# Splitting the own tokens' weights in high and low halves and multiplying them in three passes, with larger rings for the last weights

## The chip, the cores and the metric

The program runs on the eight cores of one Trainium2 chip, two dies of four cores, with no exchange between cores. Every core does the same list of instructions on its own share of the tokens; the time of a run is that of the slowest core, in device microseconds (us). Engines: PE is TensorE (PEld its weight load), DVE is VectorE, ACT is ScalarE, POOL is GpSimd, SP is SyncE, which here only issues DMAs.

## What is computed

One layer of a decoder trunk, for 1024 prompt tokens and eight samples of eight tokens each, all in float32. Cut to what matters here:

```python
x = x + 0.5 * swiglu(rmsnorm(x, g_ffn1), w1_gate, w1_up, w1_down)
z = rmsnorm(x, g_mix) @ w_in      # mLSTM q,k,v,i,f,o | attention q,k,v | two branch gates
y_m = (mlstm heads, normalised, times gain and sigmoid(o)) @ w_up_m
y_a = (dilated attention over three windows) @ w_up_a
x = x + (sigmoid(gm) * y_m + sigmoid(ga) * y_a) @ w_out
x = x + 0.5 * swiglu(rmsnorm(x, g_ffn2), w2_gate, w2_up, w2_down)
y = rmsnorm(x, g_final)
```

D_MODEL is 1024, D_FF is 2816. Every core needs keys and values of all the tokens, so it does the first SwiGLU and the key and value projections for all 1032 tokens (1024 and its own 8 sample tokens). Queries, gates, the up and output projections and the second SwiGLU it does for its own 136 tokens alone (128 prompt tokens and 8 sample tokens).

## The kernel before, in words

**Stages.** (1) The first SwiGLU: 11 iterations, each over two tiles of 128 of the 2816 inner columns. An iteration is six "pairs" (gate and up, over three token chunks of 344) and 24 "downs", 8 output tiles for each of three chunks, which DVE adds to x (`accumulate`). (2) Units over all tokens: `km` (mLSTM keys), `vm` (values), then `ka` and `va` for three attention groups. (3) Own units: queries `qa` and `qm`, output gate `o`, branch `gate`; the last two kinds are fitted between the pieces of attention and mLSTM as fill. (4) `up` for attention and for mLSTM, `out`. (5) The second SwiGLU, `ffn` and `down`.

**Two ways to multiply.** All products over all tokens are in three passes (`three`, lines 587 to 591): weights and activations are each rounded to float32r (a "high" half), the rest is kept as a "low" half, and PE adds high by high (L589), low activations by high weights (L590) and high activations by low weights (L591). With the values projections the two operands change places (L679 to L681). Own units multiply plain float32 by float32, with one call for each tile of 128 by 128 weights (`own_unit`, L718, matmul at L732); the profile holds two MATMUL records for each such call.

```python
t = OWN_TILE[n] + k
sl, i = divmod(t, 16)
w = own_w[sl % OWN_RING // 2][:, sl % 2, i * P:(i + 1) * P]
mm = pe.matmul(bank(b, OWN), w, operand(k), start=(k == 0), stop=(k == nk - 1))
```

Own units have 880 tiles: 240 for qa, qm, o and gate, 16 for up of attention, 32 for up of mLSTM, 64 for out, 352 for ffn, 176 for down. They lie in 55 slabs of 16 tiles, 1 MB each, which SP loads in a ring of six. The weights of stages 1 and 2 pass through two raw buffers and two pairs of halves; POOL makes both halves (L566, L570), and from the first `vm` slab on ACT makes the high one (L1201).

**Order.** It is written out by hand for each engine and held together by semaphores. In stage 1 PE has banks 0 to 3 for the pairs, two for each pair in turn, and three banks for the downs. The third pair therefore waits for `pair_free`, which DVE raises when it has made the low half of pair 0's activations (L1320). DVE does `raw_lows` (low halves of the normalised x straight from x, L1293), `invert` (1 over the root, L1262), `add_square` (L1287), and `pair`: scale both banks (L1315), multiply by silu (L1318), low half (L1320). ACT makes silu and the high half in between. The downs' additions (L1327) come after the sixth pair. Before attention, DVE's `weight_arguments` (L1453) reads the rows in bank 4 and writes `wT`, which lies where h was, so it waits for the last unit over all tokens; the first attention scores (`att_scores`, L743) overwrite bank 4 and wait for it.

Of the kernel before, what the change touches and what calls it, by code (L numbers as in the profile page):

```python
# [21 lines left out]
P = 128  # L22
# [80 lines left out]
def bank_of(n):  # L103
    return n % 2 if INDEX[("o", 0)] <= n < INDEX[("up", 0, 0)] else n % 4


def slab_of(n):

    u = UNITS[n]
    return {"km": lambda: S_KM + u[2] // 2, "vm": lambda: S_VM + u[1], "ka": lambda: S_A + 2 * u[1],  # L110
            "va": lambda: S_A + 2 * u[1] + 1}[u[0]]()


LAST_OF_SLAB = {slab_of(n): n for n in range(N_ALL)}
# [12 lines left out]
OWN_LAST = {}
for n_ in range(N_ALL, len(UNITS)):
    for t_ in range(OWN_TILE[n_], OWN_TILE[n_] + tiles_of(UNITS[n_])):
        OWN_LAST[t_ // 16] = n_  # L130


# [32 lines left out]
def program(nc, ffn1, mixw, ownw, xT, cols, times, amask, smask, cos_t, sin_t, state, kc_in, vc_in,  # L165
            y_out, c_out, m_out, cs_out, ms_out, k_out, v_out, vs_out):
    ctx = ExitStack()
    with ctx:
# [32 lines left out]
        raw = place("raw", [P, 2, SLAB])  # L201
        whi = place("whi", [P, 2, SLAB], F32R)
        wlo = place("wlo", [P, 2, SLAB], F32R)
# [5 lines left out]
        assert at[0] - TEMP >= 3 * 4096  # L209
# [1652 lines left out]
```

## Time and profile before

| | us |
|---|---|
| median of 3 runs | 1359.95 |
| lowest and highest | 1331.29, 1418.38 |
| the profiled execution | 1343.37 |
| its span, slowest core (core 4) | 1341.5 |
| its spans, all cores | 1298.5 to 1341.5 |

The span runs from the first to the last instruction of a core; the profiled execution's own time is 1.9 us more. Rows of groups give "busy us, mean ns of one, idle before". PE's records overlap, as the start of a matmul does not wait for the end of the one before: the pace is found from a count and a stretch, not from the mean of one. "Clock" is the granted TensorE clock as a share of 2.4 GHz.

### The profile page before, as it was taken

What the parts mean: (1) busy time and instruction counts of PE and PEld (TensorE: products, weight loads), DVE (VectorE), ACT (ScalarE), POOL (GpSimd) and SP (SyncE); (2) the same over time, 40 slices, a digit from 0 to 9 for tenths busy, and PEclk for the clock granted to TensorE, in tenths of its full rate; (3) what the DMA queues carried; (4) which work ended last, traced back from release to release, by engine and by line L of the source; (5) the groups of instructions that cost most, each with busy time, mean ns of one, the idle gap of its engine ahead of it and who ended that gap; (6) DMA issues with size and microseconds to landing.
All of it is one profiled execution on the core that took longest, in us unless ns stands there. A gap on an engine that the chain in (4) does not pass through costs nothing.

```text
span 1341.5 us, 18827 instructions; the slowest of 8 cores (1298.5 to 1341.5 us)
## 1 busy us (share of the span) xinstructions
PE 1276.7 (95%) x8339; PEld 1243.6 (93%) x8339; DVE 455.7 (34%) x824; ACT 218.0 (16%) x487; POOL 335.3 (25%) x110
## 2 busy tenths in 40 slices
PE   5699999999999999999999989999999999999997
PEld 5599999999999999999999979998899988799997
DVE  3843333333332324242424278105543121410001
ACT  4520101010101010101010234221124211210010
POOL 1241424242433334242424535211140000000000
PEclk8799999999999999999999988887898887778899
DMA  9100111101010101111010101010019722256663
GB/s 283 40 32 32 57 38 34 61 32 64 32 64 32 64 32 57 39 35 60 32 64 32 64 33 55 32 64 31 33 53 302 224 95 95 96 189 240 234 246 121
DMA packets 18977, 114.83 MB, mean 86 GB/s; under 512 B 2216, under 2 KB 4648, under 8 KB 5968
## 3 DMA queue, kind: packets, MB, share of 16 engines
q1 hardware_dynamic: 18896, 113.63, 24.9%
q8 instruction: 66, 1.08, 0.3%
q14 instruction: 15, 0.12, 0.0%
HBM read 111.89 MB, written 1.73 MB: 85 GB/s over the span
## 4 chain that ended last, share of the span: by engine, by line
PE 87%; DVE 6%; ACT 3%; POOL 1%; issue 1%; DMA 1%; DVEq 0%; SPq 0%; ACTq 0%; POOLq 0%
PE ps L589 19%; PE ps L591 18%; PE ps L590 18%; PE ps L732 17%; PE ps L679 2%; PE ps L681 2%; PE ps L680 2%; PE ps L757 1%; DVE ps L1315 1%; PE ps L828 1%; DVE h_lo L1293 1%; DMA x<-xT 1%; POOL wlo L570 1%; PE ps L771 1%; DVE ps L1318 1%
## 5 line engine op out<-in xcount | busy, mean ns | idle before, releaser
L589 PE MATMUL ps<-h_hi,whi 128*128 128x344 f32 (+2 forms) x1216 | 398.1, 327 | 27.4 <-DVE wlo L1299 12.6
L590 PE MATMUL ps<-h_lo,whi 128*128 128x344 f32 (+2 forms) x1216 | 395.0, 325 | 0.0
L591 PE MATMUL ps<-h_hi,wlo 128*128 128x344 f32 (+2 forms) x1216 | 394.9, 325 | 0.0
L589 PEld LDWEIGHTS ps<-h_hi,whi 128*128 128x128 f32 x1216 | 235.8, 194 | 29.1 <-issue 24.0
L590 PEld LDWEIGHTS ps<-h_lo,whi 128*128 128x128 f32 x1216 | 235.5, 194 | 0.9 <-issue 0.7
L591 PEld LDWEIGHTS ps<-h_hi,wlo 128*128 128x128 f32 x1216 | 235.7, 194 | 0.0
L566 POOL TENSOR_TENSOR whi<-raw,con 128x2048 fp32r<-128x2048 f32 x31 | 111.9, 3609 | 470.5 <-PE ps L591 470.5
L570 POOL TENSOR_TENSOR wlo<-raw,whi 128x2048 fp32r<-128x2048 f32 (+1 forms) x39 | 179.9, 4612 | 140.9 <-ACT whi L1201 138.5
L1327 DVE SCALAR_TENSOR_TENSOR x<-ps,x 128x344 f32<-128x344 f32 x264 | 133.7, 515 | 98.8 <-PE ps L591 98.7
L1315 DVE TENSOR_TENSOR ps<-ps,rstd 128x688 f32<-128x688 f32 x66 | 58.2, 882 | 301.0 <-PE ps L591 301.0
L589 PE MATMUL ps<-act_hi,whi 128*128 128x344 f32 x432 | 139.1, 322 | 6.9 <-DVE x L1327 6.9
L591 PE MATMUL ps<-act_hi,wlo 128*128 128x344 f32 x432 | 138.7, 321 | 0.0
L590 PE MATMUL ps<-act_lo,whi 128*128 128x344 f32 x432 | 138.1, 320 | 0.0
L1067 ACT ACTIVATE silu<-ps 128x344 f32<-128x344 f32 x66 | 30.2, 458 | 609.0 <-DVE ps L1315 609.0
L732 PE MATMUL ps<-h,own_w 128*128 128x136 f32 x704 | 95.2, 307 | 2.0 <-DVE h L1591 2.0
L732 PEld LDWEIGHTS ps<-h,own_w 128*128 128x128 f32 x704 | 95.1, 217 | 2.2 <-issue 2.2
L589 PEld LDWEIGHTS ps<-act_hi,whi 128*128 128x128 f32 x432 | 81.3, 188 | 9.5 <-DVE x L1327 9.5
L590 PEld LDWEIGHTS ps<-act_lo,whi 128*128 128x128 f32 x432 | 81.4, 188 | 0.0
L591 PEld LDWEIGHTS ps<-act_hi,wlo 128*128 128x128 f32 x432 | 81.2, 188 | 0.0
L679 PE MATMUL ps<-whi,h_hi 128*128 128x256 f32 (+1 forms) x248 | 76.6, 309 | 0.1
L681 PE MATMUL ps<-wlo,h_hi 128*128 128x256 f32 (+1 forms) x248 | 74.6, 301 | 0.0
L680 PE MATMUL ps<-whi,h_lo 128*128 128x256 f32 (+1 forms) x248 | 74.6, 301 | 0.0
(253 smaller groups left out, 1294.5 us busy)
## 6 DMA issues: line engine op xcount, KB each, us to landing
own_w<-ownw SPq DMA_DIRECT2D x55, 1024.0 KB, 5.0
raw<-ffn SPq DMA_DIRECT2D x32, 1024.0 KB, 4.9
raw<-mixw SPq DMA_DIRECT2D x9, 1024.0 KB, 5.1
x<-xT SPq DMA_DIRECT2D x2, 1376.0 KB, 18.7
x<-xT SPq DMA_DIRECT2D x2, 688.0 KB, 8.5
kc<-kc_in SPq DMA_DIRECT2D x1, 1152.0 KB, 17.9
vc<-vc_in SPq DMA_DIRECT2D x1, 1152.0 KB, 21.1
raw<-mixw SPq DMA_DIRECT2D x1, 1056.0 KB, 4.8
```

Source lines behind the costliest of these rows:

```text
L566: pool.tensor_tensor(hi, raw[:, j, 0:w], con[:, C_ONES:C_ONES + 1].to_broadcast([P, w]), ALU.mult).then_inc(hi_split, 1)
L570: pool.tensor_tensor(lo, raw[:, j, 0:w], hi.bitcast(F32), ALU.subtract).then_inc(slab_ready, 1)
L589: pe.matmul(out, w_hi, x_hi, start=start, stop=False)
L590: pe.matmul(out, w_hi, x_lo, start=False, stop=False)
L591: return pe.matmul(out, w_lo, x_hi, start=False, stop=stop)
L679: pe.matmul(out, h_hi[:, k, toks], w_hi[:, cl], start=(k == 0), stop=False)
L680: pe.matmul(out, h_lo[:, k, toks], w_hi[:, cl], start=False, stop=False)
L681: mm = pe.matmul(out, h_hi[:, k, toks], w_lo[:, cl], start=False, stop=(k == KT - 1))
L732: mm = pe.matmul(bank(b, OWN), w, operand(k), start=(k == 0), stop=(k == nk - 1))
L1067: act.activation(silu[:, q % 2, :], bank(2 * (q % 2), CW), ACT.Silu).then_inc(silu_done, 1)
L1315: tt(both, both, rstd[:, c, :].unsqueeze(1).to_broadcast([P, 2, CW]), ALU.mult).then_inc(gates_scaled, 1)
L1327: stt(x[:, c, d, :], bank(4 + v % ACCS, CW), 0.5, x[:, c, d, :], ALU.mult, ALU.add).then_inc(acc_free, 1)
```

## The change

What it does, edit by edit:

- **Own weights in halves.** Each own slab is now split like the others and each own tile is multiplied by `three` (now L685 to L687): 2640 matmuls of 136 columns in place of 880 float32 ones. The activations of the own units (ho, yaT, oT, mg, h2, act2) get a high and a low half too, made by ACT and DVE.
- **Who splits.** ACT makes every high half from the third mixed slab on. The low half is POOL's up to own slab 16 and for slabs 18 and 20, and DVE's for own slab 17, 19 and 21 to 54, in parts of a half (DVE) or a quarter (POOL) of a slab. PE waits for parts.
- **Rings.** From own slab 20 on there are four raw buffers and five pairs of halves; up to there two and two.
- **Order of units.** The 14 units qa, qm and o come between the units over all tokens, two at a time. What follows the last unit over all tokens is now attention. In attention the second fill of each head is one unit, not two.
- **Interleaved accumulations.** In the last pair ahead of the downs DVE does two `accumulate` between its own three steps.
- **Borrowed banks.** Pair 2 of stage 1 uses banks 4 and 5, so it does not wait for pair 0. DVE and not POOL makes slab 1's low half, raw_lows of chunk 1 come ahead of `invert(0)`, and PE has pairs 0 to 3 in order with the norm sums later.
- Smaller: row maxima are added in PSUM and not through `masked`; mg and act2 products stay in PSUM until they are split; more semaphores.

The core of the diff:

```diff
-UNITS = [("km", c, h) for c in range(NC) for h in range(H)]
-UNITS += [("vm", i, t) for i in range(2) for t in range(TILES + 1)]
+UNITS = [("km", c, h) for c in range(NC) for h in range(H)] + own_q[0:2]
+UNITS += [("vm", 0, t) for t in range(TILES + 1)] + own_q[2:4]
+UNITS += [("vm", 1, t) for t in range(TILES + 1)] + own_q[4:6]
+UNITS += [("ka", 0, c, half) for c in range(2) for half in range(2)] + own_m[0:2]
...
+def half_place(s):
+
+    if s >= S_BIG:
+        return (2, 3, 4, 0, 1)[(s - S_BIG) % 5]
+    return s % 2 if s < 2 or s >= S_KM else (s - 1) % 2
...
-                if q >= 2:
+                if q >= 3:
                     pe.wait_ge(pair_free, q - 1)
...
+            def gate_bank(q):
+
+                return 4 if q == 2 else 2 * (q % 2)
...
-            def own_unit(n, operand, ready=None):
+            def own_unit(n, upper, lower, ready=None):
...
-                    w = own_w[sl % OWN_RING // 2][:, sl % 2, i * P:(i + 1) * P]
-                    mm = pe.matmul(bank(b, OWN), w, operand(k), start=(k == 0), stop=(k == nk - 1))
+                    w_hi, w_lo = halves_at(s)
+                    tl = slice(i * P, (i + 1) * P)
+                    mm = three(bank(b, OWN), w_hi[:, tl], w_lo[:, tl], upper(k), lower(k), k == 0, k == nk - 1)
...
-            pair(1, 0, 2)
-            pair(2, 1, 1)
-            pair(3)
+            pair(1, 0, 3)
+            pair(2)
+            pair(3, 1, 1)
...
-            for n in range(N_ALL, INDEX[("o", 0)]):
-                own_unit(n, mixed_operand, (lambda k: (ho_ready, k + 1)) if n == N_ALL else None)
...
-                fill(2)
+                fill(2 if h == H else 1)
...
+            def slab_highs(n):
+
+                for s in HIGH_AFTER.get(n, ()):
...
+                    for i in range(parts(s)):
+                        cl = part(s, i)
+                        act.activation(hi[:, cl], raw_at(s)[:, cl], ACT.Copy).then_inc(late_hi, 1)
...
+                if meanwhile is not None:
+                    accumulate(meanwhile)
                 dve.wait_ge(gates_scaled, q + 1)
...
+            def slab_lows(n, i=None):
...
+                        tt(lo[:, cl], raw_at(s)[:, cl], hi[:, cl].bitcast(F32), ALU.subtract).then_inc(late_lo, 1)
...
+            def second_norm():
+                invert(6)
+                for k in range(KT + 1):
+                    if k < KT:
+                        if k >= 2:
+                            dve.wait_ge(h2_ready, k - 1)
+                        own_scaled(6, k, htmp[:, k % 2, 0:OWN]).then_inc(ht_ready, 1)
+                    if k >= 1:
+                        dve.wait_ge(hhi_ready, 48 + k)
+                        tt(h2_lo[:, k - 1, :], htmp[:, (k - 1) % 2, 0:OWN], h2_hi[:, k - 1, :].bitcast(F32), ALU.subtract).then_inc(h2_ready, 1)
```

On PE, at the end of the units over all tokens, there stood in a row before (L732 are own units qa and qm, L751 and L757 the first attention scores, L828 mLSTM scores):

```order
L681 MATMUL ps<-wlo,h_hi 128x256
L732 MATMUL ps<-ho,own_w_140 128x136 [waits ho_ready,own_in0,dve_free]
L732 MATMUL ps<-ho,own_w_140 128x136 [waits ho_ready] x7
L732 MATMUL ps<-ho,own_w_140 128x136 [waits act_free]
L732 MATMUL ps<-ho,own_w_140 128x136 x7
...
L751 MATMUL ps<-amb,idb 128x416 [waits w_ready,amb_ready,dve_free]
L751 MATMUL ps<-amb,idb 128x416 x2
L757 MATMUL ps<-kaT,qa 128x416 x2
```

and now (L775 to L777 are the last unit over all tokens, L848 and L854 the scores, L925 mLSTM scores, L685 to L687 the first gate unit):

```order
L777 MATMUL ps<-wlo_59,h_hi 128x256
L848 MATMUL ps<-amb,idb 128x416 [waits w_ready,amb_ready,dve_free]
L848 MATMUL ps<-amb,idb 128x416 x2
L854 MATMUL ps<-kaT,qa 128x416 x2
...
L925 MATMUL ps<-qm,kmT 128x128 x7
L685 MATMUL ps<-ho_hi,whi_56 128x136 [waits slab_ready,dve_free,ho_copied]
L686 MATMUL ps<-ho_lo,whi_56 128x136
L687 MATMUL ps<-ho_hi,wlo_58 128x136
```

The ten own units that stood between the last unit over all tokens and the scores, 80 tiles, have moved ahead of it, and one tile is three matmuls now where it was one call.

On DVE, at the end of each iteration of the first SwiGLU, there stood before (L1315, L1318 and L1320 are the three steps of the sixth pair, L1327 the additions of the downs):

```order
L1315 TENSOR_TENSOR ps<-ps,rstd 128x2x344
L1318 TENSOR_TENSOR ps<-silu,ps 128x344
L1320 TENSOR_TENSOR act_lo<-ps,act_hi 128x344
L1327 SCALAR_TENSOR_TENSOR x<-ps,x 128x344 x24
```

and now, the same steps at L1430, L1435, L1439 and L1446:

```order
L1430 TENSOR_TENSOR ps<-ps,rstd 128x2x344
L1446 SCALAR_TENSOR_TENSOR x<-ps,x 128x344
L1435 TENSOR_TENSOR ps<-silu,ps 128x344
L1446 SCALAR_TENSOR_TENSOR x<-ps,x 128x344
L1439 TENSOR_TENSOR act_lo<-ps,act_hi 128x344
L1446 SCALAR_TENSOR_TENSOR x<-ps,x 128x344 x22
```

Two of the 24 additions have moved ahead, to where DVE waited for ACT.

## Rows read from the trace of the kernel before

**Rows 1.** Spans and mean granted clock of three of the cores

```profile
core 0: 1326.8 us, clock 0.932
...
core 4: 1341.5 us, clock 0.930
...
core 7: 1298.5 us, clock 0.975
```

**Rows 2.** The page: busy time by engine, and the chain that ended last

```profile
PE 1276.7 (95%) x8339; PEld 1243.6 (93%) x8339; DVE 455.7 (34%) x824; ACT 218.0 (16%) x487; POOL 335.3 (25%) x110
...
PE 87%; DVE 6%; ACT 3%; POOL 1%; issue 1%; DMA 1%; DVEq 0%; SPq 0%; ACTq 0%; POOLq 0%
```

**Rows 3.** Groups by shape, core 4, whole span: the own units' matmuls

```profile
L732 PE MATMUL ps<-h,own_w 128*128 128x136 f32 x704 | 95.2, 307 | 2.0 <-DVE h L1591 2.0
L732 PE MATMUL ps<-ho,own_w 128*128 128x136 f32 x480 | 63.9, 298 | 0.0
L732 PE MATMUL ps<-act,own_w 128*128 128x136 f32 x352 | 41.9, 279 | 0.0
...
L732 PE MATMUL ps<-mg,own_w 128*128 128x136 f32 x128 | 19.1, 314 | 0.0
...
L732 PE MATMUL ps<-oT,own_w 128*128 128x136 f32 x64 | 9.2, 316 | 1.8 <-DVE oT L1559 1.8
...
L732 PE MATMUL ps<-yaT,own_w 128*128 128x136 f32 x32 | 6.3, 380 | 0.0
```

**Rows 4.** Windows, cores 0 and 4: stretch, engines' busy us, clock, DMA

```profile
core 0: us, PE busy (x) PEld busy (x) DVE busy (x) ACT busy (x) POOL busy (x), PEclk, DMA share, GB/s
1200.00:1250.00 50.00, 50.00 (x434) 50.00 (x433) 3.90 (x13) 3.98 (x14) 0.00 (x0) 1.00 0.89 286
...
core 4: us, PE busy (x) PEld busy (x) DVE busy (x) ACT busy (x) POOL busy (x), PEclk, DMA share, GB/s
250.00:350.00 100.00, 99.24 (x631) 98.95 (x630) 30.81 (x53) 8.84 (x20) 39.65 (x10) 1.00 0.13 44
1200.00:1250.00 50.00, 50.00 (x361) 50.00 (x360) 3.29 (x11) 3.12 (x11) 0.00 (x0) 0.81 0.66 228
```

**Rows 5.** Timeline of the weight loads, at 159 us and at 909 us

```profile
159.33 0.19 PEld L589 LDWEIGHTS ps<-act_hi,whi 128*128 128x128 f32 x1 [1.05 <-DVE x L1327]
159.44 0.19 PEld L590 LDWEIGHTS ps<-act_lo,whi 128*128 128x128 f32 x1
...
908.89 0.19 PEld L691 LDWEIGHTS ps<-lfp,earlier 128*128 128x128 bf16 x5 [2.03 <-DVE lfp L1370]
```

**Rows 6.** The chain in order of time: float32 matmuls of 64 columns

```profile
1049.50 2.18 PE ps L771 x20
...
1115.67 2.60 PE ps L771 x20
```

**Rows 7.** Who waited for whom, PE, longest first

```profile
PE ps L589 <- DVE x L1327: 16.8, 13, 6.5
...
PE ps L589 <- DVE act_lo L1320: 10.4, 1, 10.4
PE ps L589 <- POOL wlo L559: 3.4, 1, 3.4
```

**Rows 8.** Timeline of DVE, 32 to 48 us

```profile
32.06 2.30 DVE L1262 RECIPROCAL rstd<-rstd 128x344 f32<-128x344 f32 x1 [10.99 <-ACT rstd L1035]
34.40 10.50 DVE L1293 SCALAR_TENSOR_TENSOR h_lo<-x,con,h_hi 128x344 fp32r<-128x344 f32 x8
44.82 0.87 DVE L1315 TENSOR_TENSOR ps<-ps,rstd 128x688 f32<-128x688 f32 x1
...
47.33 0.52 DVE L1320 TENSOR_TENSOR act_lo<-ps,act_hi 128x344 fp32r<-128x344 f32 x1 [0.52 <-ACT act_hi L1069]
```

**Rows 9.** Timeline of DVE around the last unit over all tokens

```profile
1010.50 3.48 DVE L1453 TENSOR_TENSOR wT<-ps,own_mask 128x1024 f32<-128x1024 f32 x3 [6.31 <-PE ps L681]
...
1015.76 1.22 DVE L1453 TENSOR_TENSOR wT<-ps,own_mask 128x1024 f32<-128x1024 f32 x1
```

**Rows 10.** Timeline of DVE: the second norm

```profile
1195.14 2.26 DVE L1591 SCALAR_TENSOR_TENSOR h<-xo,con,rstd 128x136 f32<-128x136 f32 x8
```

**Rows 11.** Groups and DMA issues: what one split, and one slab's load, take

```profile
L1201 ACT ACTIVATE whi<-raw 128x2048 fp32r<-128x2048 f32 x7 | 13.4, 1910 | 25.0 <-PE ps L591 25.0
...
L1299 DVE TENSOR_TENSOR wlo<-raw,whi 128x1024 fp32r<-128x1024 f32 x2 | 2.5, 1226 | 1.3 <-ACT whi L1055 1.3
...
L570 POOL TENSOR_TENSOR wlo<-raw,whi 128x2048 fp32r<-128x2048 f32 (+1 forms) x39 | 179.9, 4612 | 140.9 <-ACT whi L1201 138.5
...
own_w<-ownw SPq DMA_DIRECT2D x55, 1024.0 KB, 5.0
```

**Rows 12.** Groups by shape, core 4: ACT and DVE on 136 columns

```profile
L1096 ACT ACTIVATE silu<-ps 128x136 f32<-128x136 f32 x22 | 6.2, 283 | 87.7 <-PE ps L732 87.7
...
L1584 DVE TENSOR_TENSOR act<-ps,silu 128x136 f32<-128x136 f32 x22 | 6.6, 299 | 87.2 <-PE ps L732 87.2
```

More of the change, by code:

```diff
@@ L122, with slabs_of @@
 at_ = 0
-for n_ in range(N_ALL, len(UNITS)):
-    OWN_TILE[n_] = at_
-    at_ += tiles_of(UNITS[n_])
+for n_ in range(len(UNITS)):
+    if UNITS[n_][0] not in OVER:
+        OWN_TILE[n_] = at_
+        at_ += tiles_of(UNITS[n_])
 OWN_SLABS = at_ // 16
[L127 to L130, printed above, removed]
+def slabs_of(n):
+    u = UNITS[n]
+    if u[0] in OVER:
+        return [("mix", {"km": lambda: u[2] // 2, "vm": lambda: 2 + u[1], "ka": lambda: 4 + 2 * u[1],
+                         "va": lambda: 5 + 2 * u[1]}[u[0]]())]
+    return [("own", i) for i in range(OWN_TILE[n] // 16, (OWN_TILE[n] + tiles_of(u) - 1) // 16 + 1)]
@@ new lines, with raw_place @@
+SLABS = [("ffn", s) for s in range(S_KM)]
+LAST_OF_SLAB = {}
+for n_ in range(len(UNITS)):
+    for key_ in slabs_of(n_):
+        if key_ not in SLABS:
+            SLABS.append(key_)
+        LAST_OF_SLAB[SLABS.index(key_)] = n_
+POS = {key: i for i, key in enumerate(SLABS)}
+S_LATE = S_KM + 2
+S_BIG = POS["own", 20]
+S_DVE = POS["own", 17]
+BY_POOL = tuple(range(2, S_DVE)) + (POS["own", 18], POS["own", 20])
+BY_DVE = tuple(s for s in range(S_DVE, len(SLABS)) if s not in BY_POOL)
+def raw_place(s):
+    return (2, 3, 0, 1)[(s - S_BIG) % 4] if s >= S_BIG else s % 2
@@ new lines @@
+HIGH_AFTER = {}
+n_ = 0
+for s_ in range(S_LATE, len(SLABS)):
+    before_ = place_before(s_)
+    fresh_ = {0: ("up", 5, 0), 1: ("up", 7, 0), 2: ("out", 1)}
+    n_ = max(n_, LAST_OF_SLAB[before_] if before_ is not None else INDEX[fresh_[s_ - S_BIG]])
+    HIGH_AFTER.setdefault(n_, []).append(s_)
+LOW_AFTER = {}
+for n_, made_ in HIGH_AFTER.items():
+    for s_ in made_:
+        if s_ in BY_DVE:
+            LOW_AFTER.setdefault(n_ if UNITS[n_][0] == "up" and UNITS[n_][2] == 1 else n_ + (2 if UNITS[n_][0] == "ffn" else 1), []).append(s_)
@@ L200, in program @@
         RING = at[0]
[L201 to L203 removed]
+        raw, whi, wlo = ([place(f"{name}{i}", [P, (SLAB, TILE16)[i]], dt) for i in range(2)]
+                         for name, dt in (("raw", F32), ("whi", F32R), ("wlo", F32R)))
         TEMP = at[0]
@@ new lines, in residual, with own_activation @@
+            def residual(n, factor):
+                d = UNITS[n][1]
+                dve.wait_ge(proj_full, n + 1)
+                stt(xo[:, d, :], bank(bank_of(n), OWN), factor, xo[:, d, :], ALU.mult, ALU.add).then_inc(dve_free, 1)
+            def own_activation(f):
+                n = INDEX[("ffn", f, 1)]
+                b = bank(bank_of(n), OWN)
+                dve.wait_ge(proj_full, n + 1)
+                dve.wait_ge(*emptied(n - 1))
+                tt(b, b, silu[:, f % 2, 0:OWN], ALU.mult).then_inc(act2_made, 1)
@@ L1618, in _ @@
             pair(4)
-            pair(5)
-            for v in range(8, 24):
+            pair(5, 8)
+            for v in range(10, 24):
                 accumulate(v)
@@ L1638, in _ @@
             steps_of(3, 0, 5)
-            pair(Q_LAST + 5)
-            for i in range(8):
+            pair(Q_LAST + 5, v + 8)
+            for i in range(2, 8):
                 accumulate(v + 8 + i)
```

519 lines of the change are left out of this document (306 added, 213 removed).

## The prediction

> **What bounds the kernel now.** I read the spans of the cores first: core 4 ends last at 1341.5 us, core 0 at 1326.8, core 7 at 1298.5, and the order of the spans goes with the granted clock, 0.930 to 0.975 [rows 1]. Then the page: PE is busy for 95% of the span and holds 87% of the chain that ended last; no other engine is above 34% [rows 2]. So what PE has to do, and at what pace, is nearly the whole time, and an edit is worth what it changes of PE's pace or of PE's few waits. The groups by shape give the own units: six groups of L732, in all 704 + 480 + 352 + 128 + 64 + 32 = 1760 records and 95.2 + 63.9 + 41.9 + 19.1 + 9.2 + 6.3 = 235.6 us [rows 3]. That is two records for each of the 880 tiles. The windows give the pace: on core 0 50 us hold 434 records at clock 1.00, 115 ns each, 230 ns a tile; on core 4 in the same stretch 361 at 0.81, 139 ns each, 277 ns a tile [rows 4]. PE never stands still there.
>
> **The change, part 1: three passes of 136 columns.** The question is what one float32r matmul of 136 columns costs, and no row of before has one: all float32r matmuls have 256 columns or more. From above the stream and from below the weight load bound it.
> - The stream: in the first SwiGLU 631 matmuls take 99.24 us, 157 ns each at clock 1.00 [rows 4], nearly all of them with 344 columns; 157 x 136/344 = 62 ns. If only columns counted, a tile would be 3 x 62 = 186 ns against 230, and the change would gain.
> - The load: each of the three passes loads its 128 x 128 weights anew. At 159 us PE had been idle, so nothing holds the loads up but one another: the load of L589 starts at 159.33 and that of L590 at 159.44, 0.11 us later [rows 5]. The same step shows after every such idle place in the trace. That a load is the floor of a matmul with few columns is seen on float32 matmuls of 64 columns: 20 records in 2.18 us, 109 ns each, where the columns alone (64 of 136 of 115 ns) would be 54 ns; at the lower clock 2.60 us, 130 ns each [rows 6]. A bfloat16 load is another thing: five start and end in 0.19 us, the time of one float32r load [rows 5].
>
> I take the load's pace, 110 ns at clock 1.00 and 132 at 0.81: the float32r load is as long as the float32 one. A tile is then 3 x 110 = 330 ns against 230, or 3 x 132 = 396 against 277; both are a factor of 1.43. On a core at clock 1.00 through the own stages it costs 880 x 100 ns = 88 us, on core 4 with its own mix of clocks 235.6 x 0.43 = 101 us. I take **+94 us** for the slowest core, as which core meets the lower clock changes from one execution to another. Bounds: -39 us (880 x 44 ns, stream alone) and +405 us (a float32r pass as dear as a float32 tile, 880 x 460 ns).
>
> The Trainium skill has a rule here (TensorE: Matmul & The Clock Gate, section "Weight-path perf modes — Fast Weight Load (FWL) and DoubleRow"): the fast load is on when there are 128 weights and the input type is not FP32; its table adds that the read is 32 bits at a time, with no win for fp32. By the first half of that a float32r load would be fast and the change would gain (the first rival); by the second it would not. The trace agrees with the second: 0.11 us from load to load at 159 us.
>
> **Part 2: splitting 55 slabs.** One slab feeds PE for 16 x 0.33 = 5.3 us. A slab costs ACT 1.91 us for the high half, then DVE 2 x 1.23 us or POOL 4.61 us for the low one, and a load lands in 5.0 us [rows 11]; each is under 5.3 us, and they work beside each other. DVE and ACT had 3.9 and 4.0 us of work in 50 [rows 4]; now they get some 23 and 18 us more. So the split is hidden as long as the ring leads. It leads by three slabs or more from own slab 22 on. With two places (up, start of out) a slab's high half starts when the slab two before is used up, and the first part is there after 1.91/4 + 4.61/4 = 1.6 us (POOL) or 1.91/2 + 1.23 = 2.2 us (DVE), ahead of the 5.3 us that PE takes for the slab between. At the start of out ACT has three slabs in a row, 5.7 us, and DVE one residual between: a microsecond or two can show. I take **+2 us**, between 0 and 15 (ten of some fourteen two-place slabs late by 1.5 us).
>
> **Part 3: entry to attention.** The ten units that moved stood between the last unit over all tokens and the scores. Behind them DVE did `weight_arguments`, four times 1.2 us, which may start only when that last unit is done: 3.48 us for three from 1010.50, and 1.22 for the fourth [rows 9]. The scores overwrite its bank and wait; nothing on PE stands between now. PE idles 4 x 1.2 = 4.9 us; behind the waiting scores stand mLSTM scores and the first gate units, which could have run. **+5 us**, 0 to 8.
>
> **Part 4: second norm.** Before, DVE wrote eight h in 2.26 us [rows 10]. Now each goes DVE, ACT, DVE, with two in flight: per k two DVE steps of 0.3 us [rows 12], so 4.8 us and a first 0.9 us for the hops, 5.7 us until the last k, against 2.3; PE's own tiles cover some. **+3 us**, 1 to 5. The same three steps for mg and act2 are hidden, a unit of ffn being 2.6 us.
>
> **Part 5: start.** PE waited 10.4 us for pair 0's low half and 3.4 us for POOL's low half of slab 1 [rows 7]. Both waits lose their reason. What is late next: DVE stood idle 10.99 us up to 32.06 and then needed 10.5 us for the low halves of chunk 1 [rows 8]; these move ahead of the reciprocal. After them DVE still has pair 0, pair 1, eight squares' sums, pair 2, chunk 2 and the last sums in a row before the first additions, and pair 3 waits for pair 1. So of 13.8 us I give back a third: **-9 us**, 0 to -13.8.
>
> **Part 6: interleaved additions.** PE waited for L1327 16.8 us in 13 places, the longest 6.5 [rows 7]. The additions it waits for now start 0.9 us into the sixth pair and not after its three steps and ACT's two, about 2 us earlier, so the shorter twelve waits go (16.8 - 6.5 = 10.3 us, of which two are in iterations with other waits: 9) and the long one shrinks by 2. **-11 us**, -7 to -13. That time only counts if PE's next pair does not wait for DVE; DVE has 31 us of work in 100 there [rows 4].
>
> **Sum.** 94 + 2 + 5 + 3 - 9 - 11 = +84 us on the profiled execution's 1343.4 us: **1427 us**, 6% slower. That execution is 17 us (1.2%) below the median shown, 1359.95, whose three runs spread over 1331 to 1418; against the median it is 5% slower. A change of under 2% could hardly be told from none here.
>
> **Rivals.**
> - *Weight loads are hidden or fast.* A pass is 62 ns, the own units gain 39 us, and the sum is -39 + 10 - 20 = -49: 1294 us, faster. For it: bfloat16 loads are that fast [rows 5]. Against: every pair of float32r loads after an idle place. It decides as soon as a load takes under 77 ns, where three passes equal the float32 tile. Chance 0.07.
> - *The high weights are loaded once for two passes.* L589 and L590 use the same weights. Two loads of 110 ns make 220 against 230 ns: -9 us for the 880, 1324 us in all with the other terms, within 2%. Against: in rows 5 both L589 and L590 have a load. Chance 0.05.
> - *Splitting bounds the own stages.* If POOL or DVE's order lets the ring run dry (15 us in place of 2) and the entry to attention costs 8: 1443 us. For it: two places only, POOL's 4.61 us near PE's 5.3. Chance 0.12.
> - *Few float32r columns are streamed slowly.* A pass at the float32 tile's 230 ns gives +405 us: some 1738 us. No row speaks for it; none with under 256 columns excludes it. Chance 0.03.
>
> In sentences apart, as they rest on a page: the Trainium skill (the same page, section "Back-to-back issue gap") gives 81 ns for a stream of loads and matmuls of 128 columns. An estimate from it is 3 x 81 = 243 ns a tile, 11 us more than before in all, which would end near no change; the 109 ns of rows 6 speak against it.
>
> **How the numbers follow.** The forecast has 0.73; with the split rival, slower by over 2% has 0.88. Its own range: the own term 75 to 105 (clock 1.00 nearly throughout on the core that ends last, which saves core 4 some 25 us, up to 0.81), the others -24 to +10, gives 1385 to 1460. The rivals on both sides hold 0.15, so the range is this with the split case and a median some 10 us above the profiled execution: 1385 to 1465. Faster 0.07, same 0.05, slower 0.88.
>
> **What would show it.** In the profile after: 50 us of ffn should hold some 450 MATMUL records of 136 columns at clock 1.00 (110 ns) and 380 at 0.81; PEld busy throughout; no wait of a pair for act_lo at 48 us; x L1446 waits near 2 to 5 us in all; one wait of about 5 us for wT ahead of L848. 800 records or more in 50 us would make the prediction wrong in sign; waits of PE for wlo of over 15 us would make part 2 wrong.

## The result, and the profile after

The changed kernel takes 1617.35 us (median of 4 runs, 1606.61 to 1633.2); the kernel before took 1345.62 us beside it (4 runs, 1329.52 to 1418.38). The ratio is 1.213, with a 95% interval of 1.1971 to 1.2289: slower, by far more than the 1427 us of the forecast and outside its range. Ratios leave out runs that were disturbed by a lower clock on one die; medians below still hold them, which is why some highest values stand apart.

The profiled execution took 1611.04 us. Its cores agree, where those of before did not [rows 1]:

```profile
core 3: 1596.2 us, clock 0.834
...
core 7: 1609.3 us, clock 0.819
```

The page of after, to be held against [rows 2]: busy time, the granted clock in 40 slices, and the chain that ended last.

```profile
PE 1549.2 (96%) x9219; PEld 1518.5 (94%) x9219; DVE 552.2 (34%) x949; ACT 336.7 (21%) x690; POOL 432.8 (27%) x208
...
PEclk9788889999999999999999989878955555555555
...
PE 90%; DVE 5%; ACT 2%; DMA 1%; issue 1%; POOL 1%; SPq 0%; DVEq 0%; ACTq 0%; POOLq 0%
```

PE is busy for 272 us more and still holds nine tenths of the chain. The new thing is the row of clocks: it ends in eleven 5s. From about 1170 us to the end TensorE is granted 0.50 of 2.4 GHz, the lower level of 1.2 GHz, and the other seven cores have 0.50 from 1200 us on too. Windows of core 7, with stretch, busy us and matmul count of PE, and the clock after POOL's column:

```profile
1126.00:1150.00 24.00, 24.00 (x210) 20.77 (x210) 3.99 (x9) 9.73 (x25) 10.35 (x9) 1.00 0.24 88
1157.00:1170.00 13.00, 10.69 (x67) 7.02 (x67) 5.61 (x21) 5.58 (x16) 4.94 (x4) 1.00 0.35 127
1170.00:1184.00 14.00, 12.22 (x59) 11.51 (x57) 6.90 (x18) 5.80 (x6) 0.00 (x0) 0.51 0.00 1
...
1200.00:1300.00 100.00, 92.61 (x431) 91.81 (x430) 35.48 (x60) 32.00 (x55) 10.17 (x7) 0.50 0.32 116
1300.00:1400.00 100.00, 100.00 (x470) 100.00 (x470) 27.73 (x40) 24.60 (x40) 0.00 (x0) 0.50 0.30 105
```

From 1300 us on 470 matmuls take 100 us, 213 ns each and 638 ns a tile, where [rows 4] have 115 ns each and 230 ns a tile. The timeline of PE has the same two paces, first in the gate units, then in ffn:

```profile
1126.76 0.27 PE L686 MATMUL ps<-ho_lo,whi 128*128 128x136 f32 x1
1126.87 0.28 PE L687 MATMUL ps<-ho_hi,wlo 128*128 128x136 f32 x1
...
1320.00 0.41 PE L686 MATMUL ps<-h_lo,whi 128*128 128x136 f32 x1
1320.22 0.41 PE L687 MATMUL ps<-h_hi,wlo 128*128 128x136 f32 x1
1320.43 0.41 PE L685 MATMUL ps<-h_hi,whi 128*128 128x136 f32 x1
```

Starts are 0.11 us apart, then 0.21 to 0.22. The place of the fall, in the same view: behind the gate units, whose last pass starts at 1157.15 us, come the parts for the samples. In them PE's pieces are small and it stands still twice. The own passes behind them have the slow pace from the second on.

```profile
1157.36 4.07 PE L903 MATMUL ps<-vc,spT 128*32 128x256 f32 x18
...
1165.18 2.05 PE L971 MATMUL ps<-vm,kw 128*128 128x129 f32 x16 [0.86 <-DVE kw L1634]
...
1169.12 1.16 PE L985 MATMUL ps<-vm,kw 8*128 8x129 f32 x8 [1.45 <-DVE kw L1644]
1170.21 0.36 PE L685 MATMUL ps<-yaT_hi,whi 128*128 128x136 f32 x1
1170.37 0.41 PE L686 MATMUL ps<-yaT_lo,whi 128*128 128x136 f32 x1
1170.58 0.42 PE L687 MATMUL ps<-yaT_hi,wlo 128*128 128x136 f32 x1
```

Whom PE waited for (us in total, times, longest), in answer to [rows 7]:

```profile
PE ps L685 <- DVE wlo L1414: 11.6, 1, 11.6
PE ps L685 <- DVE x L1446: 10.4, 2, 6.1
PE ps L695 <- DVE ssum L1401: 6.1, 2, 5.6
PE ps L704 <- ACT sq L1111: 5.0, 3, 3.0
PE ps L848 <- DVE wT L1572: 4.9, 1, 4.9
PE ps L685 <- DVE oT_lo L1686: 3.9, 1, 3.9
PE ps L685 <- DVE h_lo L1764: 2.7, 1, 2.7
...
PE ps L685 <- POOL wlo L667: 0.9, 1, 0.9
```

The waits are not the story: the thirteen for x have become two, the one for wT has the forecast 4.9 us, and the splits of the weights hold PE up for 0.9 us in all. The excess is pace. 640 of the 880 tiles (16 + 32 up, 64 out, 352 ffn, 176 down) lie behind 1170 us. At 638 ns a tile they cost 640 x 0.308 = 197 us more than at the forecast's 330 ns (clock 1.00), and 640 x 0.242 = 155 us more than at its 396 ns (0.81). The forecast missed by 1611 - 1427 = 184 us.

### The profile page after: what moved, and what is told of

Same layout as the page of the kernel before. It is cut to its first block, busy times and chain, and to the rows that moved or that the text cites. A ratio compares the mean times of both kernels' runs of the same rounds, so it can differ in the third digit from the quotient of the medians.

```text
span 1609.3 us, 21120 instructions; the slowest of 8 cores (1596.2 to 1609.3 us)
## 1 busy us (share of the span) xinstructions
PE 1549.2 (96%) x9219; PEld 1518.5 (94%) x9219; DVE 552.2 (34%) x949; ACT 336.7 (21%) x690; POOL 432.8 (27%) x208
## 4 chain that ended last, share of the span: by engine, by line
PE 90%; DVE 5%; ACT 2%; DMA 1%; issue 1%; POOL 1%; SPq 0%; DVEq 0%; ACTq 0%; POOLq 0%
PE ps L685 26%; PE ps L687 26%; PE ps L686 26%; PE ps L775 2%; PE ps L777 2%; PE ps L776 2%; PE ps L854 2%; DVE htmp L1385 1%; PE ps L925 1%; DMA raw<-ffn 1%; DVE ssum L1401 1%; PE ps L868 1%; PE ps L704 0%; ACT h_hi L1138 0%; PE ps L936 0%
## 5 line engine op out<-in xcount | busy, mean ns | idle before, releaser
L685 PE MATMUL ps<-h_hi,whi 128*128 128x344 f32 (+3 forms) x1680 | 577.3, 344 | 15.8 <-DVE wlo L1414 11.6
L686 PE MATMUL ps<-h_lo,whi 128*128 128x344 f32 (+3 forms) x1680 | 574.5, 342 | 0.0
L687 PE MATMUL ps<-h_hi,wlo 128*128 128x344 f32 (+3 forms) x1680 | 574.5, 342 | 0.0
L685 PEld LDWEIGHTS ps<-h_hi,whi 128*128 128x128 f32 x1680 | 377.6, 225 | 18.0 <-issue 15.2
L686 PEld LDWEIGHTS ps<-h_lo,whi 128*128 128x128 f32 x1680 | 377.5, 225 | 0.9 <-issue 0.7
L687 PEld LDWEIGHTS ps<-h_hi,wlo 128*128 128x128 f32 x1680 | 377.7, 225 | 0.0
L667 POOL TENSOR_TENSOR wlo<-raw,whi 128x512 fp32r<-128x512 f32 (+2 forms) x139 | 280.2, 2043 | 230.1 <-ACT whi L1199 227.6
L687 PE MATMUL ps<-act_hi,wlo 128*128 128x344 f32 (+1 forms) x608 | 213.1, 351 | 0.0
L685 PE MATMUL ps<-act_hi,whi 128*128 128x344 f32 (+1 forms) x608 | 213.0, 350 | 0.0
L686 PE MATMUL ps<-act_lo,whi 128*128 128x344 f32 (+1 forms) x608 | 212.6, 350 | 0.0
L1446 DVE SCALAR_TENSOR_TENSOR x<-ps,x 128x344 f32<-128x344 f32 x264 | 136.1, 516 | 100.3 <-PE ps L687 99.6
L1430 DVE TENSOR_TENSOR ps<-ps,rstd 128x688 f32<-128x688 f32 x66 | 58.2, 882 | 313.6 <-PE ps L687 313.5
L685 PEld LDWEIGHTS ps<-act_hi,whi 128*128 128x128 f32 x608 | 141.5, 233 | 0.0
L687 PEld LDWEIGHTS ps<-act_hi,wlo 128*128 128x128 f32 x608 | 141.3, 232 | 0.0
L775 PE MATMUL ps<-whi,h_hi 128*128 128x256 f32 (+1 forms) x248 | 72.0, 290 | 0.0
L777 PE MATMUL ps<-wlo,h_hi 128*128 128x256 f32 (+1 forms) x248 | 70.7, 285 | 0.0
```

The costliest lines, as they stand in the source:

```text
L667: pool.tensor_tensor(lo[:, cl], raw_at(s)[:, cl], hi[:, cl].bitcast(F32), ALU.subtract).then_inc(slab_ready, 1)
L685: pe.matmul(out, w_hi, x_hi, start=start, stop=False)
L686: pe.matmul(out, w_hi, x_lo, start=False, stop=False)
L687: return pe.matmul(out, w_lo, x_hi, start=False, stop=stop)
L775: pe.matmul(out, h_hi[:, k, toks], w_hi[:, cl], start=(k == 0), stop=False)
L777: mm = pe.matmul(out, h_hi[:, k, toks], w_lo[:, cl], start=False, stop=(k == KT - 1))
```

## The experiments

Theories. **Clock:** passes of 136 columns per weight load do not bring the granted clock back once it has been lowered ahead of them, so PE stays at 1.2 GHz; the loads alone cost only what was forecast. (The first expectations hold an earlier form, in which narrow passes lower the clock by themselves; e8 and e11 decide between the two.) Rivals: **load** (the lower pace is no matter of the clock's grant but of the three loads, DMA traffic or banks, and stays with other columns), and **splits** (the cost lies in splitting and in the hops between ACT and DVE). Unless said otherwise an edit is made to the changed kernel, in the one line of `own_unit` that multiplies a tile:

```diff
 mm = three(bank(b, OWN), w_hi[:, tl], w_lo[:, tl], upper(k), lower(k), k == 0, k == nk - 1)
```

**e1_two_copies.** The three loads stay, each pass has 272 columns.

```diff
-mm = three(bank(b, OWN), w_hi[:, tl], w_lo[:, tl], upper(k), lower(k), ...)
+two = lambda v: v.unsqueeze(1).to_broadcast([P, 2, OWN])
+out = ps[:, b, 0:2 * OWN].rearrange("p (i t) -> p i t", i=2)
+mm = three(out, w_hi[:, tl], w_lo[:, tl], two(upper(k)), two(lower(k)), ...)
```

> The changed kernel, with every own pass given its 136 columns twice (272 columns, the second copy into unused columns of the same bank, which nothing reads): same loads, same splits, same waits, twice the columns. Clock theory (passes that load 128 weights for 136 columns leave the array so little used that the grant falls to half for the rest of the run): the grant stays near 1.00 or 0.81, a pass takes 124 ns (272 x 0.457), a tile 375 ns and not 640, and the time falls by some 180 us to about 1430 us, although twice the columns are multiplied. Rival, idle time sets the clock off (the 3.9 us wait ahead of up for mLSTM): the grant still falls at about 1165 us, a pass takes 227 ns or more at half clock and the time rises to about 1640 us. Rival, the splits on ACT, DVE and POOL bound the own stages: within 1% of 1611 us.

Measured: 1445.83 us (1441.92 to 1477.28), 1.0901 times before (1.0872 to 1.0931). With twice the columns the kernel is some 170 us quicker than the changed one (timed on another chip; against before, it is 9% slower and not 21%). Its cores have clocks of 0.958 to 0.979, and the window of core 0 that answers to the 470 matmuls in 100 us above has 387 in 50:

```profile
1300.00:1350.00 50.00, 50.00 (x387) 50.00 (x386) 22.17 (x32) 19.71 (x32) 0.00 (x0) 0.93 0.46 167
```

The same loads, splits and buffers, and more work on PE: load and splits as causes of the excess fall. The idle places are the same too, so they alone do not explain it either.

**e2_one_float32.** All splits stay, each tile is one float32 matmul; the low halves are made and not multiplied.

```diff
-mm = three(bank(b, OWN), w_hi[:, tl], w_lo[:, tl], upper(k), lower(k), ...)
+mm = pe.matmul(bank(b, OWN), w_hi[:, tl].bitcast(F32), upper(k).bitcast(F32), ...)
```

> The changed kernel, with one float32 multiplication of the high halves for each own tile in place of the three passes (the low halves are still made, but not multiplied): all splits, rings, orders and waits stay. Clock theory: two records of 115 ns a tile as before the change, clock near 1.00, and the whole returns to the forecast without its own term, 1343 + 10 - 20 = about 1335 us (1310 to 1350). Split rival: it stays above 1450 us, as ACT, DVE and POOL have the same work.

Measured: 1314.82 us (1311.68 to 1319.5), ratio 0.9928 (0.9902 to 0.9955), with clock 1.00 and 434 matmuls in 50 us at 1200 us, which is the pace of core 0 in [rows 4]:

```profile
1200.00:1250.00 50.00, 50.00 (x434) 50.00 (x433) 37.45 (x55) 31.60 (x54) 0.00 (x0) 1.00 0.81 285
```

The clock comes back with the float32 tiles, in the changed kernel's own order and with its idle places. Most of the 20 us under the expected time are the chip: before took 1322.8 us beside it (median of 7), so the kernel gained 8 us where the terms of parts 2 to 6 gave 10.

Against b3_both, timed on the same chip and without the splits and what hangs on them, e2 is 8.5 us slower. That is less than splits, entry to attention and second norm cost, because the clocks differ: from 1200 to 1290 us the cores of b3_both have 0.88 to 0.92 and those of e2 1.00. By PE's waits at full clock the cost is some 18 us: 4.9 for wT, 9.9 for the squares of the second norm (1.1 in b3_both), 4.5 for `oT_lo` (1.8 for oT), 2.7 for `h_lo` (2.0 for h) and 1.5 for mg (0.6). The squares are late because they stand behind slabs on ACT: eight pieces, 5.96 us, lie ahead of the first one.

**b3_both, b1_interleaved, b2_start.** The kernel before with the interleaved additions (part 6), with the borrowed banks and the new order at the start (part 5), and with both. Nothing of the computation changes. Cut to the core (b1, then b2):

```diff
-            def pair(q):
+            def pair(q, meanwhile=None):
...
+                if meanwhile is not None:
+                    accumulate(meanwhile)
```

```diff
+        def gate_bank(q):
+            return 4 if q == 2 else 2 * (q % 2)
...
-                if q >= 2:
+                if q >= 3:
...
+            first_slab_low(2)
+            first_slab_low(3)
```

> The kernel before with the interleaved additions and the borrowed banks (with the new start order and DVE's low half of slab 1), own units in float32 as before. By parts 5 and 6 of the prediction -9 and -11 us: ratio 0.985 (0.978 to 0.995). Rival, DVE's chain takes the waits over: ratio 0.995 to 1.005.

> The kernel before with the interleaved additions alone. Part 6 of the prediction said -11 us (0.9917). The trace of the run with both edits shows PE's short waits for L1327 gone in the steady iterations and 10.5 us in two places left: so -6 to -8 us, ratio 0.994 to 0.996.

> The kernel before with the borrowed banks and the new start order alone. Part 5 said -9 us (0.993); both edits together gave 0.987, so what is left for this one is -9 to -11 us, ratio 0.991 to 0.994. Rival, the two overlap (both let DVE's additions start earlier in iteration 0): each alone gives more than its share and the two ratios multiply to less than 0.985.

Measured: both together 1306.27 us (1305.56 to 1409.78), ratio 0.987 (0.9849 to 0.989). This is 1.3% below before, under 2% but with an interval clear of 1, and far below the changed kernel. Apart: b1 1338.77 us (6 runs), b2 1358.3 us (8 runs), before 1359.81 beside them (11 runs). These two medians come without an interval, so I size the parts from the traces, by DVE's last addition of the first SwiGLU:

```profile
813.56 0.52 DVE L1327 SCALAR_TENSOR_TENSOR x<-ps,x 128x344 f32<-128x344 f32 x1 [0.54 <-PE ps L591]
```

```profile
796.77 0.52 DVE L1329 SCALAR_TENSOR_TENSOR x<-ps,x 128x344 f32<-128x344 f32 x1 [0.43 <-PE ps L586]
```

The first row is before (core 4), the second b3_both (core 3): 16.8 us. Cores that were near clock 1.00 throughout stage 1 end it at 811 to 815 us before, at 807 to 811 with b2, at 795 to 798 with b1 and at 793 to 797 with both. So the interleaved additions are worth about 16 us and the start about 3; both expectations missed (6 to 8 us for b1, 9 to 11 for b2). Of the 16 us, 1.0 us comes from each of the nine iterations in the middle (69.0 us each before, 68.1 with b1, by DVE's last addition), and 4 to 5 from iteration 0. Where the 11 us missing from the start went, the waits of b2_start show:

```profile
PE ps L584 <- DVE x L1325: 22.2, 13, 7.9
...
PE ps L594 <- DVE ssum L1284: 5.1, 2, 4.9
```

Its first "down" starts at 55.56 us, but then PE waits 8.3 us for x (7.9 of it at once) and 4.9 us for the sums of squares, where before had 2.6 and 2.1 in that stretch. So some 9 us come back as waits for DVE, which bounds iteration 0: PE only gets there earlier.

**e3_first_pass_double.** Only the high-by-high pass gets 272 columns.

```diff
+pe.matmul(out, w_hi[:, tl], two, start=(k == 0), stop=False)
+pe.matmul(bank(b, OWN), w_hi[:, tl], lower(k), start=False, stop=False)
+mm = pe.matmul(bank(b, OWN), w_lo[:, tl], upper(k), start=False, stop=(k == nk - 1))
```

> The changed kernel, with the 136 columns given twice in the first of the three passes only: 544 columns for three loads where the change has 408. Clock theory leaves two outcomes: if that is enough use, clock near 1.00 and 111 + 111 + 124 = 346 ns a tile, about 1405 us; if not, half clock and 213 + 213 + 227 = 653 ns, about 1620 us. The idle rival and the split rival say about 1620 us.

Measured: 1599.52 and 1648.7 us. The clock fell as in the changed kernel (0.50 on all cores from 1250 us on), and 462 matmuls (154 tiles, 649 ns each) take 100 us:

```profile
1300.00:1400.00 100.00, 100.00 (x462) 100.00 (x461) 26.87 (x39) 24.10 (x39) 0.00 (x0) 0.50 0.30 102
```

**e7_two_loads.** The reverse: one load less. The high weights are loaded once and multiply the high activations twice over (the product of the low activations is left out), the low weights keep 136 columns.

```diff
+pe.matmul(out, w_hi[:, tl], two, start=(k == 0), stop=False)
+mm = pe.matmul(bank(b, OWN), w_lo[:, tl], upper(k), start=False, stop=(k == nk - 1))
```

> The changed kernel, with two matmuls a tile in place of three: the high weights with 272 columns (the high half of the activations twice; the product with their low half is left out), then the low weights with 136. The same 408 columns a tile as the change, but two loads. If the columns per load decide the grant (204 here, 181 in the run with one double pass, which fell; 272 in the run with two copies, which did not), either outcome is open; if it holds, a tile is 2 loads or 125 + 111 = 236 ns, about as a float32 tile, and the whole 1320 to 1340 us; if it falls to half, 227 + 213 = 440 ns and 1460 to 1480 us.

Measured: 1343.8 us (12 runs), ratio 0.993 (0.9874 to 0.9985), on a chip where before takes 1357.71. The clock comes back: from 1200 to 1250 us it is 1.00 on seven cores and 0.98 on the slowest, core 3:

```profile
1200.00:1250.00 50.00, 50.00 (x415) 50.00 (x415) 35.30 (x52) 29.91 (x51) 0.00 (x0) 0.98 0.67 237
```

**e9_one_pass.** Is it the number of passes? One pass of high by high; both low products are left out.

```diff
-mm = three(bank(b, OWN), w_hi[:, tl], w_lo[:, tl], upper(k), lower(k), ...)
+mm = pe.matmul(bank(b, OWN), w_hi[:, tl], upper(k), ...)
```

> The changed kernel, with the first of the three passes alone (high by high; both other products are left out): 136 columns for each load as in the change, a third of the passes. If the number of columns to a load decides, the grant is 0.50 in the up, out, ffn and down stages here too and a pass takes 213 ns: 1611 - 2 x 213 ns x 640 - 2 x 111 ns x 240 = about 1285 us. If the length of the stages or the number of passes decides, the grant stays up and a pass takes 111 ns: about 1220 us. ACT's 1.9 us and DVE's 2.5 us for a slab of 16 tiles may then show, as PE takes 1.8 us for it at full clock.

Measured: 1294.95 us, one run. A third of the matmuls, and each still has 213 ns at clock 0.50:

```profile
1200.00:1250.00 50.00, 50.00 (x237) 50.00 (x236) 37.49 (x54) 35.12 (x58) 0.00 (x0) 0.50 0.94 310
```

So whether the clock comes back goes with the columns per load, not with the number of passes or PE's total work. Two of three passes are gone, which saves 2 x 213 ns on each of those tiles, and the kernel is no more than about 1% quicker than before, which took 1307.12 us beside it (one run).

**e5_wide_then_narrow and e6_narrow_then_wide.** Is it one level for the whole kernel, or does each stage set its own? e5 has 272 columns up to out and 136 in ffn and down, e6 the other way round.

```diff
+wide = n < INDEX[("ffn", 0, 0)]      # e6: n >= INDEX[("ffn", 0, 0)]
+two = lambda v: v.unsqueeze(1).to_broadcast([P, 2, OWN]) if wide else v
+out = ps[:, b, 0:2 * OWN].rearrange("p (i t) -> p i t", i=2) if wide else bank(b, OWN)
```

> The changed kernel, with the columns given twice in all own units ahead of the second SwiGLU (qa to out), and the plain 136 columns in ffn and down (528 tiles). Theory A, passes of 136 columns lower the grant by themselves: the second SwiGLU is entered near clock 1.00 and falls to 0.50 within its first stretch; 213 ns a pass from there: 1611 minus some 50 us for the stages ahead, about 1560 us. Theory B, the grant only stays where the stage ahead left it: it holds 1.00 and 111 ns a pass, about 1395 us.

> The other way round: 136 columns up to out, twice 136 in ffn and down. Theory A: the grant is 0.50 in up and out as in the changed kernel and comes back to 0.81 or 1.00 soon after the second SwiGLU begins: up and out about 50 us longer than in the run with two copies everywhere (1441 us), about 1490 us. Theory B (once low it stays low): 0.50 to the end, 227 ns a pass, about 1640 us.

Measured: e5 1602.65 and 1705.76 us, over the 1560 of theory A and far from the 1395 of theory B; e6 1466.62 us, near the 1490 of theory A. Windows of e5 (core 7), then of e6 (core 3); ffn begins behind the second norm, which lies before 1240 us in e5 and ends at about 1255 us in e6:

```profile
1200.00:1250.00 50.00, 44.30 (x246) 43.64 (x245) 19.88 (x37) 17.39 (x33) 0.00 (x0) 0.65 0.39 128
1300.00:1350.00 50.00, 50.00 (x236) 50.00 (x236) 13.87 (x20) 12.29 (x20) 0.00 (x0) 0.50 0.34 106
```

```profile
1200.00:1250.00 50.00, 46.86 (x218) 46.34 (x217) 20.42 (x27) 18.70 (x29) 6.95 (x4) 0.50 0.46 168
1250.00:1260.00 10.00, 6.29 (x33) 6.00 (x34) 5.66 (x17) 5.42 (x13) 0.00 (x0) 0.59 0.00 0
1260.00:1300.00 40.00, 40.00 (x323) 40.00 (x322) 18.24 (x28) 16.05 (x27) 0.00 (x0) 1.00 0.44 159
```

Wide passes bring clock 1.00 back within some microseconds (e6: they start at 1254.54 us, and have the fast pace from 1258 us), and narrow ones behind the idle places of the second norm do not in 300 us (e5). Left open: whether narrow passes themselves lower the clock, or only fail to raise it.

**e8_switch_in_ffn.** The switch from 272 to 136 columns in the middle of ffn, where PE doesn't wait.

```diff
+wide = n < INDEX[("ffn", 8, 0)]
```

> The changed kernel, with the columns given twice from the first own unit up to and with ffn 7 (128 of the second SwiGLU's 528 tiles), and 136 columns from ffn 8 on. No wait of PE lies at the switch. If passes of 136 columns lower the grant by themselves: clock 0.81 or 1.00 ahead of the switch at about 1270 us, 0.50 soon behind it, 213 ns a pass, about 1535 us in all. If it was the idle time of the second norm that lowered it in the run that switched there, and narrow passes only fail to raise it: it stays up, 111 ns a pass, about 1410 us.

Measured: 1434.57 us, one run. Core 5 around the switch (between 1250 and 1275 us), and to the end:

```profile
1250.00:1275.00 25.00, 25.00 (x211) 25.00 (x210) 12.49 (x19) 11.31 (x19) 0.00 (x0) 1.00 0.48 169
1275.00:1300.00 25.00, 25.00 (x227) 25.00 (x225) 12.37 (x18) 10.80 (x18) 0.00 (x0) 1.00 0.56 193
1300.00:1400.00 100.00, 100.00 (x898) 100.00 (x896) 41.66 (x56) 36.08 (x55) 0.00 (x0) 1.00 0.39 135
```

898 passes of 136 columns in 100 us, 111 ns each: on core 5 they hold the clock that they are entered with, and narrow passes don't lower it by themselves. Cores 2 and 3 were entered at 0.81 and went to 1.00 by themselves, at about 1355 us. So 0.81 passes off in narrow work; 0.50 did not, behind attention, in any run here. The time is some 25 us over the expected 1410, which is left open.

**e11_switch_and_idle.** e8 and one wait of PE, for a later slab's split, ahead of ffn 12.

```diff
+if n == INDEX[("ffn", 12, 0)]:
+    pe.wait_ge(*split_done(POS["own", 37]))
```

> The run with the switch at ffn 8, with one idle place put in: PE waits at the start of ffn 12 until DVE has split own slab 37, which it would need only 15 tiles x 3 later (an idle time of some 2 to 4 us, no other change). Theory: the grant, 0.81 or 1.00 ahead of it, falls to 0.50 behind it and stays there, 213 ns a pass for the 336 tiles left: 1434 + 336 x 3 x 0.095 = about 1530 us. Rival, idle time of this length does nothing to a stage of narrow passes: 1437 us.

Measured: 1540.82 us, one run. The wait was 2.9 us long, at 1309 us; core 5 before and after it:

```profile
1275.00:1305.00 30.00, 30.00 (x259) 30.00 (x258) 14.86 (x22) 12.98 (x22) 0.00 (x0) 1.00 0.56 195
1315.00:1365.00 50.00, 50.00 (x237) 50.00 (x236) 12.37 (x18) 11.07 (x19) 0.00 (x0) 0.50 0.28 95
```

```profile
PE ps L685 <- issue: 2.9, 1, 2.9
```

All eight cores have this wait of 2.9 us; on each the clock is 1.00 from 1280 to 1290 us and 0.50 from 1312 to 1320, and it stays there. One idle place, and the same code runs at half the pace to the end. The 336 tiles behind it cost 336 x 3 x 0.102 = 103 us more by the two paces. (The times of e8 and e11 differ by 106 us, but they are single runs on two chips, and before takes 1307.12 on one and 1356.21 on the other.) This is the fall of the changed kernel, made on purpose by one wait.

**e10_wide_after_idle.** The forecast's case: only the 128 tiles of up, out and ffn 0 are wide, all others have 136 columns.

```diff
+wide = INDEX[("up", 0, 1)] <= n < INDEX[("ffn", 1, 0)]
```

> The changed kernel, with the columns given twice only in up, out and the first ffn pair (128 of 880 tiles), that is behind PE's waits between attention and the second SwiGLU, and 136 columns everywhere else. Theory: narrow passes hold whichever level they find and idle places lower it, so wide passes behind the idle places are enough: ffn and down at 111 ns (clock 1.00) or 134 ns (0.81) a pass, 1400 to 1430 us, at or under the two-copies run; this is then also the time that the prediction's own sum (1427 us, clock not falling) spoke of. Rival, narrow passes lower the grant after all when the own stages ahead are narrow too: 0.50 in the second SwiGLU, about 1570 us.

Measured: 1446.82, 1585.54, 1424.46 and 1459.11 us, with before at 1356.21 (median of 7); no interval. In the profiled one ffn runs at clock 1.00 on core 0 (450 matmuls in 50 us, 111 ns) and at 0.82 on core 7 (378, 132 ns):

```profile
1250.00:1300.00 50.00, 50.00 (x450) 50.00 (x450) 24.96 (x36) 22.14 (x36) 0.00 (x0) 1.00 0.51 190
```

```profile
1300.00:1350.00 50.00, 50.00 (x378) 50.00 (x378) 21.03 (x31) 18.55 (x32) 0.00 (x0) 0.82 0.50 169
```

These are the forecast's 450 and 380, and its 110 and 132 ns. Without the run at 1585 us the times lie 68 to 103 us over before's median, and the forecast's sum was +84: with the clock kept up it holds. In the run at 1585 us cores 0 to 3 took 1574 to 1584 us at a mean clock of 0.79, and cores 4 to 7 1404 to 1443 us at 0.93 to 0.97. It has no trace, so whether cores 0 to 3 fell to 0.50 in the own stages isn't shown.

## Why the prediction was wrong

The sign was right and the size was not. By its own steps:

- **Part 1, the weight load as floor: right.** It had 110 ns a pass at clock 1.00 and 132 at 0.81. Measured 111 (e8, e10) and 132 (e10). The rivals of a fast and of a shared load fell: the 111 ns are neither 62 nor two loads for three passes. The splits rival fell with its wait, 0.9 us in place of 15 or more. The slow narrow pass came nearest in size, with 230 ns a pass and 1738 us, but by another cause: at clock 1.00 the same pass has 111 ns.
- **Part 1, "or 3 x 132 = 396 against 277": the step that failed.** It took 0.81 as the lowest clock, because before ran its own units between 0.81 and 1.00 [rows 4], and carried that over to another kind of work. The case of 0.50, the lower of the two levels (1.2 GHz), was missing: 213 ns a pass, 638 a tile. Before has idle places ahead of up and in the second norm too, and its clock falls there as well; windows of core 4 behind the samples' parts and in the second norm show the fall and the return:

```profile
1155.00:1160.00 5.00, 5.00 (x27) 4.91 (x26) 2.68 (x10) 2.31 (x4) 0.00 (x0) 0.60 0.00 0
1160.00:1165.00 5.00, 3.25 (x25) 2.95 (x24) 2.27 (x11) 0.00 (x0) 0.00 (x0) 0.81 0.62 203
...
1197.00:1200.00 3.00, 3.00 (x17) 3.00 (x16) 0.40 (x2) 0.28 (x1) 0.00 (x0) 0.55 0.00 0
1200.00:1205.00 5.00, 5.00 (x39) 5.00 (x38) 0.30 (x1) 0.28 (x1) 0.00 (x0) 0.81 0.49 144
```

  Its float32 tiles bring the clock back to 0.81 or 1.00 within some 5 us; e2 shows the same in the changed kernel's own order. Behind an idle place, passes of 136 columns do not: e5, e9 and e11. The own term was +94 us by the forecast. By the two paces it is 640 x 0.638 + 240 x 0.333 = 488 us, against the 235.6 us of [rows 3]: +253 us, 159 more. The other 25 us of the 184 are spread: the first SwiGLU ended at 809.9 us on core 7, only 3.6 us earlier than on core 4 of before and not 20, as its clock was 0.82 from 50 to 200 us (core 3, at 0.97 there, ended it at 792.7); parts 2 to 4 cost some 12 us in waits and not 10; and 7 us I didn't split further.
- **Part 2, splits: right for the waits it named, with gaps beside them.** +2 us forecast; of the own slabs PE waited 0.9 us for POOL's low half in the whole run. What it did not have is the chain for oT, 3.9 us for `oT_lo` against 1.8 us for `oT` before. It had seen that ACT has slabs in a row at the start of out and gave that a microsecond or two; the squares behind them hold PE up for 5.0 us at half clock, and for 9.9 us at full clock (e2).
- **Part 3, entry to attention: right.** +5 us forecast, 4.9 us for wT measured.
- **Part 4, second norm: a little small.** +3 us forecast; `h_lo` 2.7 us against 2.0, and squares 5.0 us against 1.1: +4.6 us. Parts 2 to 4 together were 10 us by the forecast, some 12 us by the waits of the changed kernel (4.9 + 2.1 + 0.7 + 3.9) and some 18 us at full clock (e2), where ACT and DVE have less time behind PE.
- **Part 5, start: mis-sized.** -9 us forecast, about -3 us by b2. The two waits went as said; behind them DVE bounds iteration 0, and I had given back a third where about four fifths was due.
- **Part 6, additions: mis-sized the other way.** -11 us forecast, about -16 by b1. The short waits went, and each steady iteration of stage 1 became 1 us shorter. The forecast also wanted waits for x of 2 to 5 us in all: 10.4 us are left, in two places. Parts 5 and 6 together: -20 us forecast, 16.5 us by the medians of b3 against before on the same chip (1306.27 and 1322.8).

The forecast's own range has a slip besides: 1343.4 + 75 - 24 is 1394, where it gives 1385 as its lower end. The 1617 us lie far outside either way.

On core 7 the granted clock was 1.00 up to the samples' parts and 0.51 behind them, and it stayed at 0.50 in windows where PE and its weight load were busy for all of 100 us. The Trainium skill (TensorE: Matmul & The Clock Gate, section "What's actually happening") says that a monitor sets the clock by how busy the engine has been recently, with half of it for an idle one. By that rule the clock falls behind an idle place, and e11 agrees: 1.00 before its wait of 2.9 us, 0.50 behind it. But by the same rule a PE that is busy without a break should have come back to 1.00. The trace does not agree there: by the profile's busy share the two paces can't be told apart (the windows of e8 and e11 both have 100%), and the measurement decides.

What stays open: in which of its idle places each core of the changed kernel would have lost the clock without the first one (on core 7 the samples' parts come first, and the norm would have done it too, as in e5); what held cores 0 to 3 back in e10's run of 1585 us; and why passes between the attention scores do sometimes get the clock back, as the windows below show. Whether it was the idle time in the samples' parts or their small matmuls that lowered the clock of the changed kernel is open as well: e11 shows that idle time is enough, and the last section that a busy stretch can do it too. The runs have 136 and 272 columns a load and two mixtures, so I draw no border between them.

## What to carry to other kernels

Where passes are as short as their weight load, work out the time at both levels of TensorE's clock, and ask at every idle place or stretch of small matmuls ahead of a long stage whether the work behind it will bring the clock back: here the same passes cost 111 or 213 ns, and one wait of 2.9 us decided which. Splitting a float32 product in three passes costs for 136 columns even at full clock (333 against 230 ns a tile), since each pass loads its weights anew. Whether it pays for the 344 columns of stage 1, no run here compared. And before crediting a removed wait, look whether the engine that takes its place was idle only because PE came late.

## What the runs showed of the hardware

- The granted clock has memory: 136-column passes ran for 140 us at clock 1.00 in e8 and for over 400 us at 0.50 in the changed kernel, with PE busy for 100% of the windows shown of e8, and of those of the changed kernel from 1300 us on.
- The level of 0.81 is another matter: on four cores of e10 and two of e8 narrow passes at 0.81 or 0.82 went on to 1.00 by themselves before 1360 us, without a pause of PE. From 0.50 none did behind the second norm.
- The recovery isn't the same everywhere. In the changed kernel's attention stage, behind 32-row and small matmuls, own passes ran on at clock 1.00 in one place and at 0.50 in another (core 7):

```profile
1051.00:1055.00 4.00, 4.00 (x38) 4.00 (x38) 0.50 (x1) 0.28 (x1) 0.00 (x0) 1.00 0.10 24
1073.00:1083.00 10.00, 10.00 (x49) 10.00 (x49) 1.22 (x1) 2.36 (x5) 4.07 (x4) 0.50 0.01 2
```

  In between the clock fell with no idle place: it was 1.00 up to 1066 us and 0.50 from 1068 us, while PE was busy for all of it and waited for nothing. What it did there was 20 score matmuls of 32 rows (L854, 5.18 us from 1064.11 us). So a wait isn't the only thing that lowers the clock.
- A busy PE can hide it: e9 leaves out 1760 of 2640 passes of the changed kernel and is only about 1% quicker than before, as what is left runs at half the clock.
